# Differential attention, RG-LRU trunk: subln, transpose and store per job inside the attention loop

### What does this kernel compute?

```python
q = q.reshape(B, nb, 128, H, 2, d); s = einsum('bqhmd,bkhmd->bhmqk', q, k) / sqrt(d)
p = softmax(s, -1); a = p[:, :, 0] - lam * p[:, :, 1]
o = einsum('bhqk,bkhe->bqhe', a, v)                     # per head, 128 wide
att = rms_norm(o, g_subln) * (1 - lam_init) * silu(g_att)
...
out = concat([att, lru], -1) @ w_out
```

### Which lines change?

After each job's combination VectorE squares and sums that job's output. Eight key tiles later in the list ScalarE computes the inverse root as Ln and Exp in place of Sqrt and a VectorE reciprocal, and three tiles after that come the scaling, the transposes, the copy and the store. Whatever is left when the tiles end is listed behind the last one. The scaling of the gates by `gs` is listed ahead of the jobs.

```diff
@@ -417,10 +417,9 @@
     o1 = ar.alloc([4, 128], F32)
     rden = ar.alloc([8], F32)
     avs = ar.alloc([8, 129], F32)
-    ss_h = ar.alloc([20], F32)
-    rs_h = ar.alloc([20], F32)
-    att_b = ar.alloc([20, 128], BF16)
-    mixo = [ar.alloc([512], BF16) for _ in range(2)]
+    ssj = ar.alloc([3, 4], F32)
+    att_b = ar.alloc([12, 128], BF16)
+    mixo = [ar.alloc([512], BF16) for _ in range(3)]
 
     pool("memset", [], ["vh1"], vh[:, :, 128:130], 1.0)
     pool("memset", [], ["vp1"], vp[:, :, 128:130], 1.0)
@@ -433,7 +432,7 @@
     ecount = [0]
     scount = [0]
 
-    def attention_jobs(jobs):
+    def attention_jobs(jobs, h):
         items = []
         for ji, jb in enumerate(jobs):
             for kt in range(len(jb[0])):
@@ -488,15 +487,43 @@
                 dve("tensor_scalar", ["avs", "rden"], ["o1"], o1[:, qs, :], avs[:, r1, 0:128], rden[:, r1:r1 + 1], None, ALU.mult)
                 dve("scalar_tensor_tensor", ["avs", "rden", "o1"], [("o", o_tile0 + qs)], o_all[:, o_tile0 + qs, :],
                     avs[:, r2, 0:128], rden[:, r2:r2 + 1], o1[:, qs, :], ALU.mult, ALU.add)
-
+            sl = ji % 3
+            okk = [("o", o_tile0 + qs) for qs in range(nqs)]
+            dve("tensor_tensor", okk + ["o1"], ["o1"], o1[:, 0:nqs, :], o_all[:, o_tile0:o_tile0 + nqs, :], o_all[:, o_tile0:o_tile0 + nqs, :], ALU.mult)
+            dve("tensor_reduce", ["o1"], [("ssj", sl)], ssj[:, sl, 0:nqs], o1[:, 0:nqs, :], AX.X, ALU.add)
+
+            def part2():
+                act(ssj[:, sl, 0:nqs], ssj[:, sl, 0:nqs], AF.Ln, [("ssj", sl)], [("ssj", sl)], scale=1.0 / 128, bias=EPS)
+                act(ssj[:, sl, 0:nqs], ssj[:, sl, 0:nqs], AF.Exp, [("ssj", sl)], [("ssj", sl)], scale=-0.5)
+
+            def part3():
+                for qs in range(nqs):
+                    t_ = o_tile0 + qs
+                    dve("scalar_tensor_tensor", [("o", t_), ("ssj", sl), ("gatt", t_ // 4)], [("att", sl)], att_b[:, sl * 4 + qs, :], o_all[:, t_, :],
+                        ssj[:, sl, qs:qs + 1], gatt[:, t_, :], ALU.mult, ALU.mult)
+                for qs in range(nqs):
+                    tr(bank_bf(7)[:, qs * 128:(qs + 1) * 128], att_b[:, sl * 4 + qs, :], [("att", sl)], [("ps", 7)])
+                dve("tensor_copy", [("ps", 7)], [("mixo", sl)], mixo[sl][:, 0:nq], bank_bf(7)[:, 0:nq])
+                dma("sync", mix_d[h * 128:(h + 1) * 128, o_tile0 * 128:o_tile0 * 128 + nq], mixo[sl][:, 0:nq], [("mixo", sl)], [], ("mixo", sl))
+
+            pending.append([cur[0] + 8, part2])
+            pending.append([cur[0] + 11, part3])
+
+        pending = []
+        cur = [0]
         n = len(items)
         issue_S(0)
         if n > 1:
             issue_S(1)
         for idx in range(n):
+            cur[0] = idx
             if idx + 2 < n:
                 issue_S(idx + 2)
             issue_AV(idx)
+            while pending and pending[0][0] <= idx:
+                pending.pop(0)[1]()
+        while pending:
+            pending.pop(0)[1]()
 
     for h in range(8):
         w = wA[h % 2]
@@ -586,25 +613,10 @@
             ktl = [(kTp[:, s * 256 + t * 128:s * 256 + (t + 1) * 128], "kTp") for t in range(2)]
             vl = [(vp[:, s * 2 + t, 0:129], ("vp", s)) for t in range(2)]
             jobs.append((ktl, vl, qTp[:, s * 256:(s + 1) * 256], 256, 16 + s * 2, ["qTp", "vp1"]))
-        attention_jobs(jobs)
-        note('h%d subln' % h)
-        okeys = [("o", i) for i in range(20)]
-        for g in range(5):
-            dve("tensor_tensor", okeys[4 * g:4 * g + 4] + ["o1"], ["o1"], o1, o_all[:, 4 * g:4 * g + 4, :], o_all[:, 4 * g:4 * g + 4, :], ALU.mult)
-            dve("tensor_reduce", ["o1"], ["ss_h"], ss_h[:, 4 * g:4 * g + 4], o1, AX.X, ALU.add)
-        act(ss_h, ss_h, AF.Sqrt, ["ss_h"], ["ss_h"], scale=1.0 / 128, bias=EPS)
-        dve("reciprocal", ["ss_h"], ["rs_h"], rs_h, ss_h)
         gk = [("gatt", i) for i in range(5)]
         pool("tensor_tensor", gk + ["gs"], gk, gatt, gatt, bcast_mid(gs, 20), ALU.mult)
-        for i in range(20):
-            dve("scalar_tensor_tensor", [("o", i), "rs_h", ("gatt", i // 4)], [("att", i // 4)], att_b[:, i, :], o_all[:, i, :], rs_h[:, i:i + 1],
-                gatt[:, i, :], ALU.mult, ALU.mult)
-        for g in range(5):
-            ms = g % 2
-            for ii in range(4):
-                tr(bank_bf(7)[:, ii * 128:(ii + 1) * 128], att_b[:, g * 4 + ii, :], [("att", g)], [("ps", 7)])
-            dve("tensor_copy", [("ps", 7)], [("mixo", ms)], mixo[ms], bank_bf(7)[:, 0:512])
-            dma("sync", mix_d[h * 128:(h + 1) * 128, g * 512:(g + 1) * 512], mixo[ms], [("mixo", ms)], [], ("mixo", ms))
+        attention_jobs(jobs, h)
+        note('h%d subln' % h)
     P.set_fence()
 
     ar.off = xbase
```

### What did one profiled run look like?

The page is one execution under the profiler, slowest core; times in us unless marked ns, Lnnn a source line. Parts: engine busy times, 40 slices in busy tenths (PEclk is TensorE's granted clock), DMA queues, the critical chain, the costliest instruction groups (busy, mean ns, idle before and its releaser), DMA issues.

```text
span 3055.5 us, 50635 instructions; the slowest of 8 cores (3025.3 to 3055.5 us)
## 1 busy us (share of the span) xinstructions
PE 2250.2 (74%) x17988; PEld 1316.3 (43%) x18064; DVE 1095.0 (36%) x2036; ACT 1734.2 (57%) x2297; POOL 458.5 (15%) x390
## 2 busy tenths in 40 slices
PE   5458986986996995995995995993566555556197
PEld 5345554554553663663663663662122222112043
DVE  0533025125115116115115115114666666666221
ACT  0522982981891891892792792792565556656111
POOL 1002101101101101101101101000122222222133
PEclk9977898997997997997997997996777776677599
DMA  6730100100100100100100000002000000000576
GB/s 169 244 106 13 24 3 10 24 3 10 24 3 9 24 4 9 24 3 9 24 4 9 10 3 9 8 2 37 0 16 16 16 16 16 0 16 9 105 211 174
DMA packets 94821, 108.43 MB, mean 35 GB/s; under 512 B 53616, under 2 KB 76400, under 8 KB 94064
## 3 DMA queue, kind: packets, MB, share of 16 engines
q0 software_dynamic: 35584, 51.42, 7.8%
q1 hardware_dynamic: 58992, 53.78, 6.0%
HBM read 98.91 MB, written 26.23 MB: 41 GB/s over the span
## 4 chain that ended last, share of the span: by engine, by line
PE 65%; DVE 12%; issue 9%; ACT 8%; DMA 4%; POOL 1%; DVEq 1%; ACTq 0%; SPq 0%; POOLq 0%
PE psum L243 64%; DVE arena L257 12%; ACT arena L251 6%; DMA arena<-w_ada 1%; ACT L251 1%; PE psum L247 1%; DMA arena<-w_out 1%; ACT arena L253 1%; DVEq L139 1%; DMA arena<-mix_d 1%; POOL arena L257 0%; DMA arena<-ck 0%; DMA arena<-w_lru 0%; DMA mix_d<-arena 0%; ACTq L139 0%
## 5 line engine op out<-in xcount | busy, mean ns | idle before, releaser
L243 PE MATMUL psum<-arena 128*128 128x129 bf16 (+7 forms) x17508 | 2186.5, 285 | 502.2 <-DVE arena L257 276.4
L243 PEld LDWEIGHTS psum<-arena 128*128 128x128 bf16 (+2 forms) x17584 | 1272.2, 103 | 1416.4 <-issue 960.9
L251 ACT ACTIVATE arena<-psum 128x1024 bf16<-128x1024 f32 (+5 forms) x1568 | 1269.3, 947 | 648.4 <-PE psum L243 523.4
L257 POOL TENSOR_TENSOR arena<-arena 128x512 bf16<-128x512 f32 (+5 forms) x276 | 384.6, 1397 | 1166.0 <-DVE arena L257 765.9
L257 DVE COPY arena<-psum 128x128 f32<-128x128 f32 (+4 forms) x240 | 99.1, 424 | 1029.2 <-PE psum L243 960.0
L257 DVE SCALAR_TENSOR_TENSOR arena<-arena 128x128 bf16<-128x128 f32 (+6 forms) x473 | 253.0, 543 | 191.2 <-ACT arena L251 111.3
L247 PE MATMUL psum<-arena 128*128 128x128 bf16 x480 | 63.6, 303 | 290.2 <-DVE arena L257 271.1
L251 ACT ACT_TABLE_LOAD x67 | 86.0, 1283 | 321.8 <-DVE arena L257 168.1
L251 ACT ACTIVATE arena<-arena 128x512 f32<-128x512 f32 (+5 forms) x276 | 169.0, 632 | 104.4 <-DVE arena L257 86.4
L257 DVE TENSOR_TENSOR arena<-psum,arena 128x512 f32<-128x512 f32 (+2 forms) x201 | 128.1, 674 | 198.2 <-PE psum L243 167.6
L251 ACT ACTIVATE arena<-psum,arena 128x512 f32<-128x512 f32 (+2 forms) x274 | 162.4, 630 | 64.3 <-PE psum L243 34.7
(11 more groups left out here) (26 smaller groups left out, 201.9 us busy)
## 6 DMA issues: line engine op xcount, KB each, us to landing
arena<-xs SPq DMA_DIRECT2D x48, 512.0 KB, 4.8
arena<-w_ada POOLq DMA_DIRECT2D x12, 1024.0 KB, 7.2
arena<-mix_d SPq DMA_DIRECT2D x20, 512.0 KB, 6.5
arena<-w_att POOLq DMA_DIRECT2D x8, 1024.0 KB, 9.9
y_s<-arena POOLq DMA_DIRECT2D x16, 512.0 KB, 5.3
mix_d<-arena SPq DMA_DIRECT2D x48, 128.0 KB, 1.7
arena<-xp SPq DMA_DIRECT2D x8, 512.0 KB, 4.9
arena<-w_lru POOLq DMA_DIRECT2D x8, 512.0 KB, 6.5
```

Source lines behind the costliest of these rows:

```text
L243: P.add("tensor", lambda e: e.matmul(out, lhsT=lhsT, rhs=rhs, start=start, stop=stop, skip_group_check=skip), reads, writes)
L251: P.add("scalar", lambda e: e.activation(out=out, in_=in_, func=func, scale=scale, bias=bias), reads, writes)
L257: P.add(eng, lambda e: getattr(e, name)(*args, **kw), reads, writes)
```

### How long did it take before?

| | us |
|---|---|
| timed runs | 3092.53 and 3259.97 (median 3176.25) |
| profiled execution, its own time | 3057.06 |
| its span, slowest core (core 6) | 3055.5 |
| spans of the 8 cores | 3025.3 to 3055.5 |
| TensorE matmul busy | 2250.2 (74%) |
| ScalarE busy | 1734.2 (57%) |
| VectorE busy | 1095.0 (36%) |
| GpSimd busy | 458.5 (15%) |
| ScalarE table loads | 67, 86.0 us in all |
| chain that ended last | PE 65%, DVE 12%, issue 9%, ACT 8%, DMA 4% |

### What happened to the run time?

Faster: a run takes 2.8% less time than it did.

| | before | after |
|---|---|---|
| ratio of times, 95% interval | | 0.9715 (0.9681 to 0.9749) |
| median of the timed runs, us | 3093.01 (10 runs) | 2966.09 (11 runs) |
| lowest | 3037.74 | 2949.24 |
| profiled execution, its own time | 3057.06 | 2954.00 |
| span of core 3, us | 3033.9 | 2952.5 |

The kernel is 2.85% faster, about 87 us of 3040. The ratio leaves out executions in which the cores of a die ran at a lower clock; the medians in the table still contain them, which is why they differ by more than the ratio. The slowest core of the profiled execution is core 3 now and was core 6 before, and core 6 had also come late to its first attention job (first eviction at 343.9 us against 327.9 on core 3). So the two profiles are compared on core 3, where the span fell by 81.4 us.

The account below looks back on a forecast made before the run. VectorE was taken to bound the end of each head, TensorE and ScalarE the loop. 112 us gained less 36 us paid, net 76 us from 3057 and 3093 us, gave 2981 to 3017 us; predicted 3005 us, range 2950 to 3110 us.

Parts of the forecast that it names:

- The end of the head: From the fourth job's first eviction to the next projection: 38.0 us, of which 24 us remain, 14 us less per head.
- combining: At the end of a head, VectorE's combining after the fourth job's first eviction stays, 12.9 us.
- squares and sums: At the end of a head, one group and two halves remain of five groups: 3.4 us of 8.25 us.
- the eight scalings with their transposes and copies: At the end of a head: eight of 20 scalings remain, 3.3 us; four rounds of transposes and copies, 4.4 us.
- The rounds of transposes: At the end of a head, six rounds of transposes and copies, 6.6 us, become four, 4.4 us.
- The loop: ScalarE's small activations and table load, with the twelve transposes, cost about 4.5 us per head, 36 us in all.
- The table load: In the loop, one ScalarE table load per head costs 1.28 us.
- The three pairs of small activations and the twelve transposes: In the loop: Ln and Exp pairs at some 0.8 us each; with transposes and table load about 4.5 us per head.
- The assumption on table sets: Ln and the loop's Exp live in one ScalarE table set, so a head still has two loads.
- the rival with eleven more loads per head: Ln and Exp reload tables at all six jobs: 113 us in all, about 3110 us; no chance of its own.
- The sum: Over eight heads, 112 us gained at the ends less 36 us paid in the loop: net 76 us.
- the base: Starting time the 76 us were taken from: profiled 3057 us and the lower timed 3093 us, giving 2981 to 3017 us.

### Why was the prediction right?

**The main cause.** The kernel is 2.85% faster because VectorE's work on finished jobs no longer stands between a head's last key tile and the next head's projection. TensorE takes instructions in order, and at the end of a head it waited for VectorE to combine the last jobs and then to square, scale and copy the output of all six. (A job is 512 queries against 36 key tiles, four per head, or 256 prompt queries against two, two per head.) With the work of three jobs done inside the loop, the time from the fourth job's first eviction to the next projection, the end of a head, fell from 37.7 to 23.2 us on core 3, and TensorE's transposes waited 97 us for VectorE over the eight heads where they had waited 212 us; its other waits for VectorE and ScalarE in these heads grew by 32 us. With the squares alone left in the loop and all else deferred to the end, the end took 32.0 us and the kernel 0.986 of the time before. With Ln and Exp put into the old place of Sqrt and reciprocal and nothing moved, the time did not change (0.9985, interval 0.9961 to 1.0009). So it is the place of the work, not the exchange of functions by itself.

**The end of the head.** The prediction left it 24 us and took 14 us off; measured were 23.2 and 14.6. Its terms held one by one: combining 12.9 us, squares and sums 3.4 us (both as forecast), and 6.9 us for the eight scalings with their transposes and copies, forecast at 7.7. (The rounds of transposes that it counted, six before and four after, include one that belongs to the next head's cached keys.)

**The loop.** The prediction charged 4.5 us per head and 4.7 were lost, but the parts are not those of the forecast, and that the sum came out is luck. The table load was priced at its own 1.28 us. With Ln replaced by Exp, which takes the load away (and leaves out the inverse root), the time from the first job's first eviction to the second's fell by 2.8 us, from 37.6 to 34.8. Of these the load cost about 1.5 us: where TensorE kept its full clock behind the load, the first head's job took 36.1 us, against 34.6 without the load. The clock cost another 1.35 us: TensorE stood idle for 1.8 us and was then, in the other cases, granted half its clock for 3.4 us. The prediction had no term for the clock. The three pairs of small activations and the twelve transposes were priced at 3.2 us and cost about 1.8 us (0.55 us for each of the two jobs without a load, 0.7 for the first). The two errors cancel. How those 1.8 us divide between activations and transposes was not tried apart; listing the transposes five tiles later moved a job by 0.1 us, or 0.3 with the load.

**The assumption on table sets.** That Ln and the loop's Exp need one load was assumed. The profile has 67 loads before and after, so the rival with eleven more loads per head did not occur. This agrees with the Trainium skill, ScalarE: Activation LUTs, Table sets: the hidden batching unit, by which one set holds exp and ln. The same page, under What ACT_TABLE_LOAD costs, gives 2.66 us for a switch, load and drain together. Here the load (557.95 us in the second head of core 3) begins 0.02 us after the exponential ahead of it ends and the next activation 0.01 us after the load ends, so the page's drain does not show and the measured 1.28 us stands.

**The sum.** Forecast were 76 us, and core 3 shows 83 us over the heads, the timed runs 87. The time itself, 2966 us, is lower than the 3005 us forecast, and near the lower bound of 2950 us, mostly because the base was set too high: the lowest of the further runs of the kernel before was 3037.74 us, where the forecast had counted down from 3057 and 3093.

### What carries over to other kernels?

Where an in-order engine ends a stage waiting for another engine's small operations, move into the stage whatever belongs to finished jobs; the end then holds only the last jobs' share, and can be summed from the rows. Spend the slack of the engine that has it, and ask for each moved piece which saturated engine touches it: here that was ScalarE, with a table load. Here a load of 1.28 us on one of two engines that keep pace cost 2.8 us, of which 1.35 us went to a fall of TensorE's clock behind the pause; so read the granted clock just behind such a pause.

### What did the runs show of the hardware?

A wait of 1.8 us inside an otherwise full stretch was followed by a fall of TensorE's granted clock to 1.2 GHz for 3.4 us, in most heads but not all: of 128 heads and cores in the two kernels with the load in the loop, eight kept the full clock and took 36.0 to 36.6 us for the first job, the others 37.1 to 38.0 us. With the load taken away the longest wait in these jobs was 0.3 to 0.4 us, and the clock stayed at 1.00 in all 64 heads and cores. What decides between the two outcomes of the same wait, no run here shows. The Trainium skill, TensorE: Matmul & The Clock Gate, HAM oscillation — how this bites in real kernels, describes a kernel whose waits for DMA put the clock down again before every K-tile. The traces agree that a wait inside the work does this; the waits that the page draws are longer, and here 1.8 us were followed by a fall in 120 of 128 cases.

ScalarE's table load took 1.28 us each time, and the change of tables in the loop added nothing to it that shows (0.02 us ahead of it, 0.01 us behind it).
